# Cached keys kept with the head dimension as the row of a page, and no transposes of the pages in the kernel

**Profiler page.** How to read it: one execution, slowest core, us unless ns; L and a number is a source line. 1 busy time by engine, 2 the same in 40 slices (tenths; PEclk the granted TensorE clock), 3 DMA queues, 4 the chain that set the end, 5 groups by cost and what they waited for, 6 DMA issues and landing times.

```text
span 1124.1 us, 12790 instructions; the slowest of 8 cores (1102.7 to 1124.1 us)
## 1 busy us (share of the span) xinstructions
PE 849.9 (76%) x4306; PEld 297.6 (26%) x4306; DVE 259.7 (23%) x753; ACT 111.9 (10%) x216; POOL 216.7 (19%) x407
## 2 busy tenths in 40 slices
PE   1386979979999985998899875666666666666664
PEld 0022323324443331423445221122112112111111
DVE  0014110102124008263132215123222222300022
ACT  0000000102112000101332100010000000000000
POOL 0689200304707882100200000000000000000000
PEclk9997989989999997998989998899999999999998
DMA  8998899899999899999986999999999999999993
GB/s 271 342 335 304 269 341 288 272 343 332 327 334 310 276 340 348 316 339 329 326 314 243 329 343 347 331 341 349 336 341 343 343 338 347 341 336 347 344 333 153
DMA packets 52606, 360.86 MB, mean 321 GB/s; under 512 B 6360, under 2 KB 6888, under 8 KB 10560
## 3 DMA queue, kind: packets, MB, share of 16 engines
q1 hardware_dynamic: 48096, 345.18, 89.6%
q0 software_dynamic: 3152, 10.88, 3.4%
q10 hardware_dynamic: 1296, 3.99, 1.3%
HBM read 358.08 MB, written 1.95 MB: 320 GB/s over the span
## 4 chain that ended last, share of the span: by engine, by line
DMA 45%; PE 35%; POOL 8%; DVE 7%; issue 4%; ACT 1%; ACTq 0%; DVEq 0%; POOLq 0%; SPq 0%
DMA ring<-w_up 22%; PE bank L657 11%; DMA ring<-w_down 10%; PE bank L634 10%; DMA ring<-w_win 5%; DMA ring<-w_out 3%; PE bank L653 3%; DMA b<-ssm_b 2%; POOL t L540 2%; PE bank L639 2%; DMA ring<-w_ada 2%; PE bank L669 2%; POOL t L538 2%; POOL G L543 1%; DVE hT L1018 1%
## 5 line engine op out<-in xcount | busy, mean ns | idle before, releaser
L657 PE MATMUL bank<-ring,h2T 128*48 128x512 f32 x704 | 171.0, 604 | 89.1 <-DMA ring<-w_up 88.3
L634 PE MATMUL bank<-ring,hT 128*128 128x512 f32 x384 | 178.5, 620 | 23.1 <-DMA ring<-w_win 11.4
L653 PE MATMUL bank<-ring,c_sil 128*2 128x512 f32 x768 | 107.1, 651 | 44.0 <-DMA ring<-w_ada 43.1
L657 PE MATMUL bank<-ring,fT 128*40 128x512 f32 x352 | 84.2, 596 | 45.0 <-DMA ring<-w_down 44.1
L857 ACT ACTIVATE rows<-bank 128x512 f32<-128x512 f32 x74 | 44.1, 596 | 636.8 <-PE bank L657 448.3
L634 PEld LDWEIGHTS bank<-ring,hT 128*128 128x128 f32 x384 | 74.5, 199 | 120.5 <-issue 120.4
L657 PEld LDWEIGHTS bank<-ring,h2T 128*48 128x48 f32 x704 | 45.5, 123 | 199.2 <-issue 199.2
L657 PE MATMUL bank<-ring,h_own 128*48 128x512 f32 x320 | 79.9, 636 | 6.4 <-DVE h_own L1022 4.0
L587 POOL COPY conv_out<-ext 128x8 f32<-128x8 f32 x22 | 4.2, 191 | 383.2 <-DVEq L1041 383.2
L669 PE MATMUL bank<-consts_s,rows 128*128 128x128 f32 x296 | 50.2, 294 | 14.2 <-ACT rows L857 13.5
L669 PEld LDWEIGHTS bank<-consts_s,rows 128*128 128x128 f32 x296 | 32.2, 145 | 80.1 <-issue 80.1
(11 more groups left out here) (292 smaller groups left out, 698.2 us busy)
## 6 DMA issues: line engine op xcount, KB each, us to landing
ring<-w_ada SPq DMA_DIRECT2D x96, 1024.0 KB, 14.3
ring<-w_up SPq DMA_DIRECT2D x88, 1024.0 KB, 19.6
ring<-w_win SPq DMA_DIRECT2D x64, 1024.0 KB, 11.2
ring<-w_down SPq DMA_DIRECT2D x43, 1024.0 KB, 19.3
ring<-w_out SPq DMA_DIRECT2D x16, 1024.0 KB, 17.8
ring<-w_ssm SPq DMA_DIRECT2D x8, 1024.0 KB, 8.9
ring<-w_att SPq DMA_DIRECT2D x8, 1024.0 KB, 6.5
ring<-w_glu SPq DMA_DIRECT2D x4, 1024.0 KB, 12.5
```

The source lines that it names most:

```text
L634: t.matmul(wide_bank(i, tt)[:], hT[:, kk, tt * P:(tt + 1) * P], cols, start=(kk == 0), stop=(kk == KD - 1))
L653: last = t.matmul(acc[k * QUAD:k * QUAD + 2, :], c_sil[:, kk, :], cols, start=(u == 0), stop=(u == count - 1))
L657: last = t.matmul(acc[rows_, :], a[:, kk, :], cols, start=(kk < 2), stop=(u == count - 1 and k >= KU - 2))
```

**Timings so far.**

- median of 3 runs: 1127.48 us (1126.34 to 1131.89)
- span of the profiled execution, slowest core (5): 1124.1 us
- spans of the eight cores in it: 1102.7 to 1124.1 us
- PE, PEld, DVE, ACT, POOL busy on core 5: 849.9, 297.6, 259.7, 111.9, 216.7 us
- read from HBM by core 5: 358.08 MB, 320 GB/s over the span
- chain that ended last: DMA 45%, PE 35%, POOL 8%, DVE 7%

**Task.**

```python
past_k = cache_k[l][page_table].reshape(dec_b, past_len, ATT_HEADS, HEAD_DIM)
...
z = jnp.einsum('bqhd,bkhd->bhqk', q[:, start:end], k[:, :nk]) * scale + b_h
log_1m = jnp.where(causal, jax.nn.log_sigmoid(-z), 0.0)
later = lax.cumsum(log_1m, axis=3, reverse=True) - log_1m
w = jnp.where(causal, jnp.exp(jax.nn.log_sigmoid(z) + later), 0.0)
```

**Patch.** On the host the cached keys are stored as physical page, head dimension, head, token, so that row d of a page holds number d of all heads and tokens, again 1024 numbers. A gathered page thus has the head dimension on the partitions and head h in columns h x 128 to h x 128 + 127, and is used directly as the operand of the score product.

P*p* now multiplies q with page p and transposes the scores of page p - 1. There are nine page steps, so Z, CS, PV and PT stand one unit earlier: 152, 156, 159, 160. P0 borrows bank 5 too. ScalarE has no part in a page step. `kTp` is gone; page 6 gets a buffer of its own in the space of `revs` and is gathered with the first six; page 7 has the space of `W1` and waits for YT instead of P0.

```diff
-PAGE_STEPS = [f"P{p}" for p in range(PAGES + 2)]
+PAGE_STEPS = [f"P{p}" for p in range(PAGES + 1)]
...
-STEP_READS = {s: 2 if s in ("kv2", "kv3") or s[0] in "PO" and s != "PT" else 1 for s in STEP_NO}
+STEP_READS = {s: 2 if s in ("kv2", "kv3", "PV") or s[0] == "O" else 1 for s in STEP_NO}
...
-    kTp = [put(f"kTp{i}", [P, HEADS, PAGE], at) for i, at in enumerate((r_c1, r_revs))]
...
-    kpage = [put(f"kpage{p}", [P, AW], at) for p, at in enumerate((r_bb1, r_ug, r_uraw, r_uraw + 4096, r_V, r_V + 4096, r_w1, r_bb1))]
+    kpage = [put(f"kpage{p}", [P, AW], at) for p, at in enumerate((r_bb1, r_ug, r_uraw, r_uraw + 4096, r_V, r_V + 4096, r_revs, r_w1))]
...
-            for p in range(6):
+            for p in range(7):
                 fetch(kpage[p], ck_d, p, S[f"k_landed{p}"])
...
-            for p, s in ((6, "YT"), (7, "P0")):
-                pool.wait_ge(S["side_done"], STEP_NO[s] + 1)
-                fetch(kpage[p], ck_d, p, S[f"k_landed{p}"])
+            pool.wait_ge(S["side_done"], STEP_NO["YT"] + 1)
+            fetch(kpage[7], ck_d, 7, S["k_landed7"])
...
                     p = int(rest)
+                    borrow_turned(name)
+                    if p == 0:
+                        pe.wait_ge(S["q_ready"], 2)
                     if p < PAGES:
                         pe.wait_ge(S[f"k_landed{p}"], 16)
                         for h in range(HEADS):
-                            last = t.transpose(bank[6 + h // 4][:, h % 4 * P:(h % 4 + 1) * P], kpage[p][:, h * HD:(h + 1) * HD], ident)
-                    if p == 0:
-                        pe.wait_ge(S["q_ready"], 2)
+                            q, c = h % 4, h // 4
+                            last = t.matmul(bank[5][q * QUAD:q * QUAD + ST, c * PAGE:(c + 1) * PAGE], qT[:, h, QP:NT], kpage[p][:, h * PAGE:(h + 1) * PAGE], start=True, stop=True)
                     if p:
-                        borrow_turned(name)
-                    if 1 <= p <= PAGES:
-                        for h in range(HEADS):
-                            q, c = h % 4, h // 4
-                            last = t.matmul(bank[5][q * QUAD:q * QUAD + ST, c * PAGE:(c + 1) * PAGE], qT[:, h, QP:NT], kTp[(p - 1) % 2][:, h, :], start=True, stop=True)
-                    if p >= 2:
                         for c in range(2):
                             last = t.transpose(bank[5][:, (2 + c) * P:(3 + c) * P], score_rows[:, c * P:(c + 1) * P], ident)
...
-                elif name[0] == "P" and name != "PT":
-                    done()
-                    p = int(name[1])
-                    if p < PAGES:
-                        for c in range(2):
-                            own.mark(a.activation(kTp[p % 2][:, 4 * c:4 * c + 4, :].rearrange("p h k -> p (h k)"), bank[6 + c][:], ACT.Copy))
-                        own.settle()
-                    act.sem_inc(S["side_read"], 1)
...
-                    if 1 <= p <= PAGES:
+                    if p < PAGES:
                         own.mark(v.tensor_copy(score_rows[:], bank[5][:, 0:2 * P]))
-                    if p >= 2:
-                        own.mark(v.scalar_tensor_tensor(out=heads(sz[:, p - 2, :], ST), in0=bank[5][:, 2 * P:4 * P].rearrange("p (h r) -> p h r", r=QUAD)[:, :, 0:ST],
+                    if p:
+                        own.mark(v.scalar_tensor_tensor(out=heads(sz[:, p - 1, :], ST), in0=bank[5][:, 2 * P:4 * P].rearrange("p (h r) -> p h r", r=QUAD)[:, :, 0:ST],
...
-    shared["cache_k"], shared["cache_v"] = (np.ascontiguousarray(a[n][0].reshape(-1, AW)) for n in ("cache_k", "cache_v"))
+    shared["cache_k"] = np.ascontiguousarray(a["cache_k"][0].transpose(0, 3, 2, 1)).reshape(-1, AW)
+    shared["cache_v"] = np.ascontiguousarray(a["cache_v"][0].reshape(-1, AW))
```

**Effect.** The kernel needs nearly the same time, 0.37% less.

The changed kernel takes 1123.4 us (median of 21 runs) against 1127.6 us for the kernel before (21 runs): 4.2 us less. The ratio is 0.9963 with a 95% interval of 0.9945 to 0.9981, that is 2.1 to 6.2 us. The ratio compares fast executions alone; in others some cores show a lowered granted clock and take longer. The forecast of 6.0 us lies just inside, but, as the rows will show, partly because its errors cancelled.

What follows compares the result with a forecast made beforehand. Weights bound the steady stream, but late TensorE starves it at 580 to 620 us. Page steps' 8.0 (core 5) or 8.9 us less 2.7 of later losses gave 5.3 or 6.2; taking 6.0, 1127.5 becomes 1121.5 us, range 1117 to 1126.5.

Steps and rivals of the forecast that it cites:

- rival 1: Whole kernel: the gain stays small, 0 to 4 us, at 1123.5 to 1127.5 us; chance 0.22.
- Where the time can be won: Weight stream behind the changed steps, 580 to 620 us: core 5 misses 13.1 us of transfer because TensorE frees slots late.
- Transposes out: Page steps: removing 64 transposes saves TensorE about 8.7 us on core 5, 8.0 us on a core without the slow group.
- Bare waits in P1, P5 and P7: With no transposes as cover, TensorE waits bare for DVE to read the turned rows: 2.6 us of new wait.
- Page steps together: All page steps, net of new waits: TensorE gains 8.0 us on core 5 and 8.9 us on core 3.
- TensorE and not the stream sets unit 168: Weight ring: unit 168 needs unit 161's slot, so TensorE finishing 161 earlier, 5.3 us on core 5, counts one to one.
- ScalarE's read behind CS: Turn after unit 158: ScalarE reads unit 157's accumulator only after CS, so TensorE idles 2.7 us, 2.3 more than before.
- Gathers taken as 0: Earlier page gathers: worth 0, bounds 1.5 us either way; TensorE's 3.12 us wait before Y1 covers page 6's cost.
- The stall left on core 5: Between P1 and P2: TensorE's unexplained 4.12 us stand on core 5, also on core 7, not core 3, stays.
- rival 2: Whole kernel: more is won, as the 4.1 us stall goes or ScalarE's wait doesn't appear; 1117 to 1119.5 us; chance 0.22.
- Rival 3: Page steps: slower, as the bare steps catch the stall more than once, 4.1 us each; three give 1133.8 us; chance 0.06.
- Rule of the most contended engine: Whole kernel: only improving the most contended engine, here DMA, helps, so nothing is won: 1127.5 us.

Runs made afterwards that it cites:

- kernel 6: The changed kernel with CS, PV and PT one unit later (behind 157, 160, 161): 6.7 ± 2.1 us below the kernel before, 4.4 ± 2.3 below the changed kernel.
- run 3: The changed kernel with page 6 of the keys gathered late again, behind YT with page 7: 1.0 ± 2.1 us above the changed kernel.

**Why the prediction was right or wrong.**

- **The time**, 1123.4 us, lies inside the stated range, but between the forecast's own band (1120.5 to 1122.5) and rival 1's (1123.5 to 1127.5): 4.2 us of gain where 6.0 were forecast.
- **Where the time can be won**, the empty queue at 580 to 620 us: right. The share there rises, and on core 5 the last landing moves by most of what unit 168's does. The 13.1 us that it had to give were core 5's, more than most cores had.
- **Transposes out, 8 us of TensorE:** right in size, and most of the gain: putting them back costs 4.2 us, where the prediction's own netting (8 less 2.6 of bare waits) gives 5.4.
- **Bare waits in P1, P5 and P7, 2.6 us:** 3.0 us, right within 0.4 us. For DVE's round in P2 to P4 no wait was forecast; it is 0.2 us each on cores 4 to 7.
- **Page steps together, 8.0 us on a core with the stall, 8.9 on one without:** mis-sized. From unit 141's end to Z it was 42.0 us without the stall and is 34.2, a gain of 5.9 us less the one unit of 1.9. With the stall it was 46.6 us and is 36.5, a gain of 8.2 us, of which some 2 us are the shorter stall.
- **"TensorE and not the stream sets unit 168":** the first step that failed, in part. It held before, not after. The cores without the stall wait 0.6 to 4.4 us for weights up to unit 156, 1.2 us on the mean of eight, and taking 3.0 us more from TensorE there gave 2.1 to 3.1 us more of such waits.
- **ScalarE's read behind CS, 2.7 us of wait:** 2.85 and 2.81 us, to the tenth. But what stands around it was left out. Before CS, TensorE waits for DVE, 1.2 us on the mean, where core 5 had no wait before. And PV runs at the lower clock for longer: 11.1 and 13.4 us on two cores. On the mean of eight that is 0.6 us more than before in the first trace; from unit 152 to 161 the loss is 2.2 us, where the prediction's terms give 1.4 (2.3 and 0.4 for PT, less P9's 0.9 and its two transposes, 0.4). On the slowest core, 6, PV alone lost 5.6 us. With kernel 6, which takes away both waits, 2.7 to 4.4 us come back at the end.
- **Gathers taken as 0, the idle time before Y1 as a harmless cover:** failed, to the good side. The idle time before Y1 is gone or shorter on seven of eight cores, the clock is lowered for less time on five, and units 128 to 141 take 2.0 us less on the mean. That the early page does it is plausible; run 3 puts it at 1.0 ± 2.1 us at the end and doesn't show it.
- **The stall left on core 5:** failed for that core. It had been read as a property of cores 4 to 7. It strikes one die of an execution: 0 to 3 in the first trace of the changed kernel, 4 to 7 in the nine others. With DVE's P0 copy now right behind P0, it costs TensorE 2.2 to 2.5 instead of 4.0 to 6.2 us. That belongs to rival 2, in part. Rival 3, the stall caught several times, did not occur: one per core at most.
- **Sum:** 5.5 us at unit 161 on the mean of eight cores against 5.3 to 6.2, and 4.2 us in the end. That the sum at unit 161 came out is luck: the gains not foreseen (2.0 us up to Y1's unit, some 2 us of stall) paid for the losses not foreseen (weights caught up, the wait before CS, clock in PV).
- **Rule of the most contended engine,** from the Trainium skill, Perfetto Trace Analysis, "Identifying the Most-Contended Engine": taken over the whole span it would have given 1127.5 us. The whole change went against that, 0.9945 to 0.9981 of before. In the page steps, once TensorE had caught up, it holds: there the bank of its own won 0.2 ± 2.2 us.
- **Bandwidth borrowed by the neighbour** (2.2 us at most): not tested. The steady stream is 340 GB/s after and 342 before in single executions, which is no evidence for a cause.

Still open: what stalls DVE (3.97 us, releaser "remote"). It comes while POOL issues its gathers and stores, and in run 3, which has one gather more in that row, it ends later: DVE stands 5.4 to 5.8 us before the copy instead of 3.9 to 4.4 in the other kernels with the new layout. That ties its end to the gathers without showing how, or why one die has it alone. Open too: how much ScalarE's copies were worth by themselves, what shortens the idle time before Y1, and how much better kernel 6 is than the changed one (4.4 us in its own call, 2.7 against the mean of the changed kernel's two).

**What to carry to other kernels.**

Price a new wait of a matmul engine with what runs behind it, and over all cores: here 2.4 us of wait in front of the longest block of matmuls cost one core 5.6 us more in lowered clock and most cores nothing. Read a new wait on more than one core before it goes into a sum; the wait before CS was missing on just the core that was read. When work is taken off the engine that is late, ask at which unit it catches up with its supply; further savings ahead of that point are returned as waits. And before a stall is put down to a core, look at whether it stays there in a second execution.

**What the runs showed of the hardware.**

- After a wait of TensorE of 2.85 us, with 0.72 us of idle time before CS some 10 us earlier, the granted clock of core 6 was 0.65 over 20 us, a level of 1.2 GHz for the greater part: 32 matmuls of PV took 7.05 instead of 3.66 us. It doesn't follow each time. In the six traces with a wait of 2.0 to 2.9 us one unit ahead of PV (48 cores), PV takes 7.85 us on 23 cores, 10.7 to 11.9 on 14 and 13.3 to 13.5 on 11. In the three with 0.37 us (24 cores) it takes 7.75 to 8.7 us on 13 and 9.4 to 11.0 on 11, and never more. So the lower clock comes in PV with either wait, and only with the long one from PV's start on; the means are 10.1 and 9.1 us.
- The same at Y1: 1.7 to 4.15 us of idle time on the eight cores of the kernel before and then 8.6 to 9.8 us for a unit that takes 7.1 at full speed. The idle time just ahead doesn't decide alone: the unit took 9.9 us behind 0.78 us (core 4 of the changed kernel) and 7.1 us behind 1.02 us (core 0).
- A pause of DVE without a named releaser at the first copy of page scores, 3.9 to 6.5 us in all, in all four cores of one die and none of the other, in each of ten traces: nine times on cores 4 to 7 and once on 0 to 3.
